# Two chained model blocks on one core: the opening loads in quarters, and a new order on POOL in the mixing stages

## What was changed

The first gate tile and the transposed x come in by four pairs of quarter loads instead of two pairs of halves; PE waits for each pair and multiplies its two slices of k, and runs 14 matmuls on ones ahead of them instead of 10. ACT takes the SiLU of gate 0 first and splits gate 1, up 1 and down 0 behind it; DVE weaves the same three tiles into its first products. The loads of the identity and of the rows of x move from behind up 1 to behind up 3. In the mixing stages POOL does convolution and pooling first and the residual rows behind them; the parameters of that norm go to `VM` (later the memory values) instead of `KT`, and ACT's wait for the residual rows moves from before the memory keys to before the memory values.

```diff
-LNP = {0: KT, 1: PR, 2: KT, 3: IG, "A": IG, "B": IG}
+LNP = {0: VM, 1: PR, 2: KT, 3: IG, "A": IG, "B": IG}
...
-                for x in range(2):
-                    sp.dma_start(hT[:, 4 * x:4 * x + 4, :], a["x_turned"][:, 4 * x:4 * x + 4, :])\
-                        .then_inc(x_in[x].add("turned"), 16)
-                    sp.dma_start(ring[:, s, x * 1024:x * 1024 + 1024].rearrange("p (k n) -> p k n", n=CH),
-                                 src[:, 4 * x:4 * x + 4, :]).then_inc(loaded[s].add(name) if x else opening_in.add("first"), 16)
+                for q in range(4):
+                    sp.dma_start(hT[:, 2 * q:2 * q + 2, :], a["x_turned"][:, 2 * q:2 * q + 2, :])\
+                        .then_inc(opening_in[q].add("x"), 16)
+                    sp.dma_start(ring[:, s, q * 512:q * 512 + 512].rearrange("p (k n) -> p k n", n=CH),
+                                 src[:, 2 * q:2 * q + 2, :]).then_inc(opening_in[q].add("gate"), 16)
...
-                    if (opening, c) == (True, 1):
+                    if (opening, c) == (True, 3):
                         sp.dma_start(ident[:], a["c_ident"]).then_inc(rows_in.add("ident"), 16)
...
-            filled(10)
+            filled(14)
... ACT
                 silu(0)
+                if opening:
+                    high(order[0])
+                    high(order[1])
                 hidden(0)
-                if not opening:
+                if opening:
+                    high(order[2])
+                else:
                     next_high((tag, "up", 0))
...
-                act.wait_ge(h_ready.sem, h_ready.at(("h", (0, L))))
                 for j in range(4):
                     slot_used(act, (f"ck{j}", L))
...
                 pe_group(("cv", L))
+                act.wait_ge(h_ready.sem, h_ready.at(("h", (0, L))))
                 memory_values(0)
...
-            for name in order[0:3]:
-                high(name)
... DVE
+                if opening:
+                    low(order[0])
                 up(0)
+                if opening:
+                    low(order[1])
                 hidden(0)
-                if not opening:
+                if opening:
+                    low(order[2])
+                else:
                     next_low((tag, "up", 0))
...
-            for name in order[0:3]:
-                low(name)
... POOL
             for L in range(LAYERS):
-                residual((0, L))
-
                 up = w(UP, 516, "p (g t) -> p g t", g=2)
...
                 done(g.tensor_tensor(pm, pm, pu[:, :, 16:272], ALU.subtract), ("pooled", L))
+                residual((0, L))
                 residual((1, L))
```

More of the change, by code:

```diff
@@ L273, in program @@
         h_ready = line("h_ready")
-        x_in = [line(f"x_in{t}", 16) for t in range(TT)]
-        opening_in = line("opening_in", 16)
+        opening_in = [line(f"opening_in{q}", 16) for q in range(4)]
         rows_in = line("rows_in", 16)
@@ L1156, in opening_columns @@
             def opening_columns(name):
-                def part(k0):
+                open_bank(0, name)
+                s = slot_of[name]
+                for q in range(4):
+                    pe.wait_ge(opening_in[q].sem, opening_in[q].at("gate"))
                     for pt in range(2):
-                        for k in range(k0, k0 + 4):
+                        for k in (2 * q, 2 * q + 1):
                             mm = pe.matmul(ps[:, 0, pt * T:pt * T + T], ring[:, s, k * CH + pt * P:k * CH + pt * P + P],
@@ L1163, in part @@
                                            skip_group_check=True)
[L1164 to L1173, removed]
+                release(mm, name)
             pe.wait_ge(dve_done.sem, dve_done.at("warm"))
-            filled(10)
+            filled(14)
             for L in range(LAYERS):
@@ L1978, in _ @@
             for x in range(2):
-                act.wait_ge(x_in[x].sem, x_in[x].at("turned"))
+                for q in (2 * x, 2 * x + 1):
+                    act.wait_ge(opening_in[q].sem, opening_in[q].at("gate"))
                 done(nc.scalar.copy(xh[:, 4 * x:4 * x + 4, :], hT[:, 4 * x:4 * x + 4, :]), ("xhigh", ("x",), x))
-            for name in order[0:3]:
-                high(name)
             for L in range(LAYERS):
```

## The computation

```python
def swiglu(x, w_gate, w_up, w_down):
    return (jax.nn.silu(x @ w_gate) * (x @ w_up)) @ w_down

for l in range(DEPTH):                                    # DEPTH = 2
    h = layer_norm(ALPHA * h + 0.5 * swiglu(h, ffn1_gate[l], ffn1_up[l], ffn1_down[l]), ln_g[l, 0], ln_b[l, 0])
    z = h @ w_in[l]
    cb, cc, ch, rq, rf, ri, rg, pu = jnp.split(z, split_at, axis=-1)
    y_conv = short_gated_conv(ch, cb, cc, conv_w[l])      # 3 taps along the tokens
    y_rec = hgrn2(rq, rf, ri, rg, lbs[l], rec_norm_g[l])
    y_pool = multiscale_pool(pu, pool_w[l], pool_scale[l])  # windows of 2, 4, 8, 16 tokens
    mix = jnp.concatenate([y_conv, y_rec, y_pool], axis=-1) @ w_out[l]
    h = layer_norm(ALPHA * h + mix, ln_g[l, 1], ln_b[l, 1])
    h = layer_norm(ALPHA * h + cross_attn(h, mem, ...), ln_g[l, 2], ln_b[l, 2])
    h = layer_norm(ALPHA * h + 0.5 * swiglu(h, ffn2_gate[l], ...), ln_g[l, 3], ln_b[l, 3])
```

## Where the time went without the edit

| | before |
|---|---|
| device time, median of 3 executions (range) | 2381.37 us (2379.91 to 2383.88) |
| profiled execution: its own time, its span | 2378.88 us, 2377.0 us |
| PE busy | 2325.1 us, 98% of the span |
| DVE, ACT, POOL busy | 1189.1 us (50%), 836.0 us (35%), 192.9 us (8%) |
| chain that ended last, by engine | PE 79%, DMA 14%, SP's queue 5% |
| PE waits listed from 185 to 345 us (mixing stage, layer 0), and from 345 to 1400 us | none |
| PE waits listed from 0 to 190 us | 1.0, 1.8 and 2.5 us, all before 30 us |

### Its profile

How to read it: one execution, slowest core, us unless ns; L and a number is a source line. 1 busy time by engine, 2 the same in 40 slices (tenths; PEclk the granted TensorE clock), 3 DMA queues, 4 the chain that set the end, 5 groups by cost and what they waited for, 6 DMA issues and landing times.

```text
span 2377.0 us, 33047 instructions
## 1 busy us (share of the span) xinstructions
PE 2325.1 (98%) x13401; PEld 1602.9 (67%) x13401; DVE 1189.1 (50%) x1621; ACT 836.0 (35%) x1028; POOL 192.9 (8%) x90
## 2 busy tenths in 40 slices
PE   9999999999999999999999999999999999999999
PEld 7889989888888998988899983333333333333335
DVE  5668866755756886675586873111211111111115
ACT  4454344544544434454448442111111111111113
POOL 0002502200200250220020000000000000000000
PEclk9999999999999999999999999999999999999999
DMA  8665454566556545455646679999999999999996
GB/s 271 222 212 165 156 194 135 185 193 196 179 193 212 163 158 194 132 189 190 199 137 202 204 296 410 428 426 428 428 426 428 428 428 428 425 429 427 428 426 244
DMA packets 222003, 666.37 MB, mean 280 GB/s; under 512 B 10035, under 2 KB 164275, under 8 KB 191300
## 3 DMA queue, kind: packets, MB, share of 16 engines
q1 hardware_dynamic: 221892, 664.77, 73.8%
HBM read 663.69 MB, written 1.05 MB: 280 GB/s over the span
## 4 chain that ended last, share of the span: by engine, by line
PE 79%; DMA 14%; SPq 5%; DVE 1%; issue 1%; ACT 0%; DVEq 0%; ACTq 0%; POOLq 0%
PE ps L830 17%; PE ps L791 13%; PE ps L812 12%; DMA ring<-in_w_up_dram 12%; PE ps L1433 9%; PE ps L818 6%; PE ps L1481 6%; PE ps L917 4%; SPq L484 2%; DMA work<-in_w_down_dram 2%; PE ps L1398 1%; PE ps L1407 1%; PE ps L1007 1%; SPq L518 1%; PE ps L1639 1%; PE ps L1273 1%
## 5 line engine op out<-in xcount | busy, mean ns | idle before, releaser
L2308 DVE TENSOR_TENSOR ring_halves<-ring,ring_halves 128x2048 fp32r<-128x2048 f32 (+1 forms) x214 | 527.1, 2473 | 195.3 <-ACT ring_halves L1739 195.0
L1739 ACT CAST ring_halves<-ring 128x2048 fp32r<-128x2048 f32 (+1 forms) x214 | 401.4, 1876 | 122.4 <-PE ps L830 90.4
L2885 DVE TENSOR_TENSOR work<-ps,work 128x256 f32<-128x256 f32 x64 | 26.8, 419 | 632.5 <-PE ps L1467 632.5
L812 PE MATMUL ps<-x_halves,ring_halves 128*128 128x512 f32 x1280 | 326.8, 392 | 2.5 <-issue 2.5
L1433 PE MATMUL ps<-ring,work 128*64 128x512 f32 x1248 | 278.1, 595 | 23.9 <-DMA ring<-in_w_up_dram 23.9
L830 PE MATMUL ps<-ring_halves,work_halves 128*128 128x512 f32 x1184 | 288.7, 391 | 0.3
L791 PE MATMUL ps<-x_halves,ring_halves 128*128 128x256 f32 x2208 | 274.7, 285 | 0.1
L791 PEld LDWEIGHTS ps<-x_halves,ring_halves 128*128 128x128 f32 x2208 | 267.7, 192 | 2.1 <-issue 0.7
L812 PEld LDWEIGHTS ps<-x_halves,ring_halves 128*128 128x128 f32 x1280 | 230.2, 189 | 43.8 <-issue 2.9
L830 PEld LDWEIGHTS ps<-ring_halves,work_halves 128*128 128x128 f32 x1184 | 221.4, 188 | 48.6 <-issue 3.0
L1727 ACT COPY hT<-ps 128x512 f32<-128x512 f32 x96 | 56.3, 586 | 496.6 <-PE ps L1433 459.6
(11 more groups left out here) (294 smaller groups left out, 2443.8 us busy)
## 6 DMA issues: line engine op xcount, KB each, us to landing
ring<-in_w_up_dram SPq DMA_DIRECT2D x77, 2048.0 KB, 37.2
work<-in_w_up_dram SPq DMA_DIRECT2D x37, 2048.0 KB, 40.8
ring<-in_w_down_dram SPq DMA_DIRECT2D x36, 2048.0 KB, 40.1
ring<-in_w_in_dram SPq DMA_DIRECT2D x52, 1024.0 KB, 5.2
ring<-in_ffn_up_dram SPq DMA_DIRECT2D x44, 1024.0 KB, 5.3
ring<-in_ffn_down_dram SPq DMA_DIRECT2D x44, 1024.0 KB, 4.9
ring<-in_ffn_gate_dram SPq DMA_DIRECT2D x43, 1024.0 KB, 5.4
work<-in_w_down_dram SPq DMA_DIRECT2D x19, 2048.0 KB, 36.0
```

The costliest lines, as they stand in the source:

```text
L812: return pe.matmul(ps[:, b, :], high[:, o:o + P], x_both[:, :, k, :], start=(k == 0), stop=(k == DT - 1))
L1739: nc.scalar.copy(second_half(high_of(name)[:], name), second_half(ring[:, s, :], name))\
L2308: v.tensor_tensor(second_half(ring_halves[s][:], name), second_half(ring[:, s, :], name), second_half(high_of(name)[:].bitcast(F32), name) ...
```

## On the chip

Run time stayed within half a per cent, up by 0.44%.

The changed kernel takes 2391.67 us, median of 7 executions (2390.08 to 2393.46), against 2381.37 us before (2379.18 to 2386.03, 7 executions beside them). The ratio is 1.0044, with a 95% interval of 1.0034 to 1.0054: it is 10.3 us slower. The profiled execution took 2391.79 us, 2390.0 us of it in the span.

A forecast was written before the change was run, and what follows sets the result against it. The prediction took PE, 98% busy, to bound the kernel. It summed 2.46 us and 0.4 us in the opening and nothing in the mixing stage to 2.9 us, forecasting 2378.5 us, range 2375.5 to 2380.8 us.

The forecast's parts named there:

- a gain of 2.9 us from the opening: Opening: PE's two idle gaps shrink, 2.46 us before up 1 and 0.4 us before the first gate matmul.
- POOL's move: Mixing stage: residual rows behind convolution and pooling gain nothing; the convolution starts no earlier and PE has no wait there.
- The 16 us that the prediction took for the rows: Mixing stage: the moved residual rows run from 279 to 295 us, ahead of the memory values that wait for them.
- the rival: Mixing stages: residual rows slow DVE's last attention levels, PE waits about 4 us a layer, near 2386.5 us; chance of slower 0.05.
- its larger term: Opening, before up 1: SiLU of gate 0 first lets DVE free bank 1 near 22 us, saving the whole 2.46 us.
- The start of the first gate matmul: Opening, 1.83 us gap after the ones: quarter loads let PE begin sooner, counted as 0.4 us.

## Looking back

### Why the prediction was wrong

It forecast 2378.5 us, a gain of 2.9 us from the opening and nothing from the mixing stage. The kernel took 2391.67 us.

**The main cause.** In both mixing stages POOL's residual rows (four elementwise operations of 128x1024) now run beside DVE's products of attention levels 7 and 8. The two engines hold each other up instruction by instruction: four DVE instructions of layer 0 took 2.89, 4.47, 2.89 and 2.74 us instead of 0.68, 2.28, 0.68 and 0.69. Level 8's factors, which DVE prepares and PE multiplies, had been ready 3.66 us ahead of PE; they came 8.6 us later, the gain of the opening set aside, so PE waited 4.80 us in layer 0 and 4.81 in layer 1. With POOL's order alone undone the kernel took 2378.28 us, 13.4 us less than the changed kernel; with the order kept but the rows started only when DVE had finished its attention scores it took 2378.03 us. Both are the changed kernel without its loss: 0.14% below before (interval 0.05 to 0.24%) and 0.17% (0.07 to 0.26%).

The Trainium skill names such a pair on its page "SBUF — State Buffer", section "Who interferes with whom": a DVE instruction with two inputs in SBUF contends with a GpSimd instruction that reads SBUF. The Trainium skill adds on the same page, in the section "SBUF: two separate sides", that the lock lasts a whole instruction and that the other engine blocks fully. The trace agrees: each held-up product ends 0.55 us after a POOL operation's end, having needed 0.68 us alone, and a POOL operation of 2.4 us alone took 4.46 us around DVE's subtraction.

**The step that failed.** The prediction put POOL's move at nothing because PE had no wait in the mixing stage to close; it cost PE 9.6 us of waiting. That PE does not wait says only that nothing is to be gained. What can be lost is the slack of the engine that feeds PE, and that was not read: the factors at 285.27 + 0.69 us, PE's matmuls at 289.62 us, 3.66 us apart. The price of POOL beside DVE stood in the trace of before too: beside the rows in their old place, four DVE subtractions took 14.41 us, against 7.91 us in the changed kernel, where POOL is idle there. That cost nothing that shows, as PE waited for none of them. The 16 us that the prediction took for the rows were a sign of it as well: the four operations take 2.4 us each where nothing meets them, 9.6 us in all. The new neighbour, DVE's last attention levels, was named only in the rival, whose 4 us a layer were worked out from no slack and no measured delay.

**The rival was named and underrated.** The prediction gave, as the strongest way to the other side, just this mechanism, with about 4 us a layer and 2386.5 us, at a chance of 0.05. The wait is of that order (4.8 us), and so is the time without the dip of the clock (2387.45 us). What it left out is the clock: after the idle stretch of layer 0 the granted clock was 0.50, the 1.2 GHz level, for about 5 us, and level 8's matmuls took 2.08 us instead of 1.05, those of the pooling 1.91 instead of 1.03. With 22 matmuls on ones put into the gap, the clock stayed at 1.00, level 8 started at nearly the same moment (291.62 us against 291.82), and the kernel took 2387.45 us: 4.2 us back. Wait and clock together cost 7.46 us in layer 0 (4.95 and 2.51) and 6.8 in layer 1 (4.96 and 1.8).

**The sum, term by term.** In the profiles: 2.75 us gained in the opening, 7.46 and 6.8 us lost in the two mixing stages (in the second, POOL's convolution starts 4.64 us late and its next work behind the stage 11.45 us), 11.3 us lost by the start of the last long group of matmuls ahead of the expert stage (1405.97 us against 1394.64). The two profiled executions differ by 12.9 us, so 1.6 us more were spent behind that point in this profile; why is not shown. The medians differ by 10.3 us.

**The opening was right in its larger term.** ACT had split three weight tiles before it took the SiLU of gate 0, and PE idled 2.46 us ahead of up 1 until the bank was free; with the SiLU first that idle time is gone. From gate 1's last matmuls to up 1's second group it took 4.54 us before (24.87 to 29.41) and takes 1.84 now (24.81 to 26.65), so the gap as listed was even 0.24 us short. No run changed the SiLU's place alone; the cause is read from these rows. The start of the first gate matmul gained nothing (7.00 us against 7.01), where 0.4 us had been counted: the 14 matmuls on ones took 6.12 us, where 10 had taken 4.14, so the four added ones took 0.50 us each where 0.41 had been counted. The two misses, 0.4 us too much here and 0.24 too little at the other gap, partly cancel: that the sum of 2.9 comes so close to 2.75 is in part luck. The gain of 2.75 us passed through the whole kernel: with POOL's order undone, the medians differ by 3.5 us (1.2 to 5.7).

**Slack, not share.** With the residual rows on half of the columns DVE was held up 4.3 us in place of 8.66, PE waited 0.5 us in place of 4.8, and the one execution took 2380.14 us. In this stage the first 3.7 us of delay cost nothing.

### What to carry to other kernels

Before work is moved on an engine that no one waits for, look up which instructions of its neighbour run at the new place, and how early their results are for the engine that bounds the kernel; compare that slack with the delay that the same pair shows elsewhere in the trace. In this kernel the same POOL work cost nothing that shows beside stretches where DVE was idle or far enough ahead. Where an idle stretch of PE of some microseconds can't be avoided, its price can include the matmuls behind it (2.5 and 1.8 us here), so look at the granted clock in short windows there.

### What the runs showed of the hardware that was not expected

- DVE and POOL did not merely slow each other: with work waiting on both they alternated, one instruction each. A POOL operation of 128x1024 elements (2.4 us alone) delayed the DVE instruction that met it by 2.05 to 2.2 us, one of 128x512 by 0.98 to 1.10 us, and the profile books the waiting as busy time of the waiting engine.
- An idle stretch of 4.8 us on PE in layer 0, after some 285 us without a listed wait, was followed by some 5 us at a granted clock of 0.50; the one of 4.8 us in layer 1 by about 3.4 us (an estimate from the means of 0.82, 0.50 and 0.83 in the windows of 2 us from 893 us on); those of 0.5 us, with the rows on half of the columns, by none.
- The matmuls on ones took 0.44 us each at the program's start (14 in 6.12 us) and 0.23 us each in the gap ahead of level 8 (22 in 5.07 us). The profile lists a granted clock of 1.00 in both places, so for the first few microseconds of the program its clock column does not account for their duration.
